# Moving one weight split between engines, joining the scores of two heads, and new filler matmuls in a two-layer decoder trunk

**Trace summary.** The page is one execution under the profiler, slowest core; times in us unless marked ns, Lnnn a source line. Parts: engine busy times, 40 slices in busy tenths (PEclk is TensorE's granted clock), DMA queues, the critical chain, the costliest instruction groups (busy, mean ns, idle before and its releaser), DMA issues.

```text
span 515.2 us, 7369 instructions; the slowest of 8 cores (512.2 to 515.2 us)
## 1 busy us (share of the span) xinstructions
PE 465.1 (90%) x2904; PEld 242.3 (47%) x2904; DVE 434.8 (84%) x500; ACT 335.4 (65%) x357; POOL 115.4 (22%) x88
## 2 busy tenths in 40 slices
PE   1999999997999679989999999699978989999995
PEld 0555555843444356654444433444543444444442
DVE  1957999968788899697869997889997987999993
ACT  4954652464453669868467765779758677878961
POOL 3820794752130359022000000210000101000000
PEclk9999999999699989999999999899998989999999
DMA  7967853020211204998999999989989999999951
GB/s 217 336 204 247 284 199 130 3 92 1 83 36 46 83 5 173 294 292 301 246 328 343 343 342 346 351 263 323 325 283 329 341 345 351 334 336 331 343 204 41
DMA packets 19633, 122.00 MB, mean 237 GB/s; under 512 B 2448, under 2 KB 3600, under 8 KB 6160
## 3 DMA queue, kind: packets, MB, share of 16 engines
q1 hardware_dynamic: 19456, 121.54, 71.1%
q10 hardware_dynamic: 144, 0.00, 0.0%
HBM read 120.88 MB, written 0.52 MB: 236 GB/s over the span
## 4 chain that ended last, share of the span: by engine, by line
PE 49%; DVE 28%; ACT 10%; DMA 8%; issue 4%; POOL 1%; DVEq 0%; POOLq 0%; SPq 0%; ACTq 0%
DVE w_lo L300 14%; PE ps L333 7%; PE ps L335 7%; PE ps L334 7%; DMA w_stage<-weights 6%; ACT w_hi L294 5%; PE ps L582 3%; DVE cum L1364 3%; PE ps L748 2%; PE ps L340 2%; PE ps L342 2%; PE ps L341 2%; PE ps L648 2%; PE ps L646 2%; PE ps L644 2%
## 5 line engine op out<-in xcount | busy, mean ns | idle before, releaser
L300 DVE TENSOR_TENSOR w_lo<-w_stage,w_hi 128x2048 bf16<-128x2048 f32 (+1 forms) x91 | 203.5, 2269 | 22.2 <-ACT w_hi L294 21.8
L294 ACT ACTIVATE w_hi<-w_stage 128x2048 bf16<-128x2048 f32 (+1 forms) x101 | 188.1, 1890 | 22.0 <-DMA w_stage<-weights 21.9
L333 PE MATMUL ps<-w_hi,featT 128*128 128x512 bf16 x256 | 98.8, 386 | 4.5 <-issue 1.6
L335 PE MATMUL ps<-w_hi,featT 128*128 128x512 bf16 x256 | 98.9, 386 | 0.0
L334 PE MATMUL ps<-w_lo,featT 128*128 128x512 bf16 x256 | 98.7, 386 | 0.0
L534 POOL TENSOR_SCALAR small<-small 128x1 f32<-128x1 f32 x4 | 5.5, 1364 | 223.9 <-ACT junk L1162 223.9
L300 POOL TENSOR_TENSOR w_lo<-w_stage,w_hi 128x2048 bf16<-128x2048 f32 x12 | 49.1, 4093 | 18.2 <-ACT w_hi L294 18.0
L333 PEld LDWEIGHTS ps<-w_hi,featT 128*128 128x128 bf16 x256 | 25.4, 99 | 34.4 <-issue 3.7
L1304 DVE TENSOR_SCALAR_CACHE_REDUCE junk<-score,small 128x1024 bf16<-128x1024 f32 x31 | 39.6, 1278 | 1.0
L335 PEld LDWEIGHTS ps<-w_hi,featT 128*128 128x128 bf16 x256 | 25.4, 99 | 31.3 <-issue 1.9
L334 PEld LDWEIGHTS ps<-w_lo,featT 128*128 128x128 bf16 x256 | 25.4, 99 | 27.1 <-issue 1.3
(11 more groups left out here) (206 smaller groups left out, 877.0 us busy)
## 6 DMA issues: line engine op xcount, KB each, us to landing
w_stage<-weights SPq DMA_DIRECT2D x102, 1024.0 KB, 10.5
xT<-xT SPq DMA_DIRECT2D x8, 512.0 KB, 10.1
gain<-gains SPq DMA_DIRECT2D x7, 512.0 KB, 10.3
w_idx<-w_idx SPq DMA_DIRECT2D x8, 194.0 KB, 9.5
sw<-spatial_w SPq DMA_DIRECT2D x1, 1024.0 KB, 10.6
v_gain<-v_rows SPq DMA_DIRECT2D x1, 1024.0 KB, 13.1
v_bias<-v_rows SPq DMA_DIRECT2D x1, 1024.0 KB, 14.7
vis<-hidden SPq DMA_DIRECT2D x1, 512.0 KB, 19.3
```

The lines of the kernel that those rows point to most:

```text
L294: eng.activation(hi, src, ACT.Copy).then_inc(self.hi_done, 1)
L300: eng.tensor_tensor(self.w_lo[SLOT_OF[g]][:, a:b], self.stage[STAGE_OF[g]][:, a:b], self.w_hi[SLOT_OF[g]][:, a:b], ALU.subtract).then_inc( ...
L333: pe.matmul(out, x_hi, hi, start=first, stop=False)
L335: return pe.matmul(out, x_lo, hi, start=False, stop=last)
```

**Timings so far.**

- median of 3 runs (lowest to highest): 515.94 us (515.7 to 528.41)
- the profiled execution's own time: 516.95 us
- its span (slowest core; all 512.2 to 515.2): 515.2 us
- PE busy: 465.1 us, 90%
- DVE busy: 434.8 us, 84%
- ACT busy: 335.4 us, 65%
- POOL busy: 115.4 us, 22%
- low halves on DVE (L300), 91: 203.5 us, 2269 ns each
- low halves on POOL (L300), 12: 49.1 us, 4093 ns each
- high halves on ACT (L294), 101: 188.1 us, 1890 ns each
- idle of PE before L582, the first matmuls: 10.8 us, until POOL w_idx L457
- mean DMA rate: 237 GB/s; in most slices after 218 us 320 to 350 GB/s

**Task.**

```python
for layer in range(2):
    g = norm_gains[layer]
    a = rms_norm(h, g[0])
    if layer == 0:
        proj = a @ w_in_even[0]                       # 1024 -> 2500 columns
        qa, ka, va, qi, ki, wi, qb, kb, vb = split(proj)
        ya = dsa_attention(...)                       # 8 heads, top 256 keys chosen by an indexer
        yb = stick_breaking_attention(qb, kb, vb)     # 8 heads, cumulative sums of log sigmoids
        y = concatenate([ya, yb]) @ w_out_even[0]
    else:
        y = spatial_gating(a, ...)                    # gMLP, 1024 -> 2 x 2048 -> 1024
    h = h + rms_norm(y, g[1])
    f = swiglu(rms_norm(h, g[2]), w_ffn_in[layer], w_ffn_out[layer])   # 1024 -> 2 x 2816 -> 1024
    h = h + rms_norm(f, g[3])
```

**Patch.** GpSimd makes the lows of groups 3 to 15 and the high of group 15 alone. ScalarE makes the highs of 13 and 14, between its operations of the last pair of stick-breaking heads. The score matmuls `z` of the two heads of a pair, which read different halves of the partitions, are issued alternately, ahead of the turns (transposes) of the pair before. The fillers are 20 bf16 matmuls of 512 columns in place of 14 float32 ones of 128, in three portions with two waits between them. Each slice of `w_idx` is loaded ahead of the slice of `xT` of the same `k`.

```diff
-POOL_HIS = (G_F0, G_F0 + 1)
+POOL_HIS = (G_F0 + 2,)
-WARM = 14
+FILL = (8, 8, 4)
...
                 for k in range(KD):
+                    sp.dma_start(self.w_idx[:, k, :], io["w_idx"][:, k, :]).then_inc(self.idx_landed[k], 16)
                     sp.dma_start(self.xT[:, k, :], io["xT"][k]).then_inc(self.x_landed[k], 16)
-                    sp.dma_start(self.w_idx[:, k, :], io["w_idx"][:, k, :]).then_inc(self.idx_landed[k], 16)
...
-                self.pool_los(pool, G_WO + 4, G_WO + 6)
+                self.pool_los(pool, G_F0, G_F0 + 3)
                 pool.wait_ge(q["gain_landed"], 64)
...
-                self.pool_los(pool, G_WO + 6, G_F0 + 14)
+                self.pool_los(pool, G_F0 + 3, G_F0 + 14)
...
-                def z(h):
-                    m, e = h // 2, h % 2
+                def z(m):
                     pe.wait_ge(q["kb_copied"], 2 * m + 2)
-                    if h == 0:
+                    if m:
+                        pe.wait_ge(q["sub_done"], 2 * m)
+                    else:
                         pe.wait_ge(q["va_copied"], NT)
-                        pe.wait_ge(q["q_copied"], 1)
-                    elif h == 1:
+                        pe.wait_ge(q["v_copied"], NT)
                         pe.wait_ge(q["q_copied"], 2)
-                        pe.wait_ge(q["v_copied"], NT)
-                    else:
-                        pe.wait_ge(q["sub_done"], h - 1)
-                    rows = slice(HD * e, HD * (e + 1))
                     for c in range(2):
-                        ins = pe.matmul(self.ps[:, 2 + 2 * e + c, :], self.qb[rows, m, :],
-                                        self.kb[rows, m, c * HALF:(c + 1) * HALF], start=True, stop=True)
-                    ins.then_inc(q["z_ready"], 1)
+                        for e in range(2):
+                            rows = slice(HD * e, HD * (e + 1))
+                            ins = pe.matmul(self.ps[:, 2 + 2 * e + c, :], self.qb[rows, m, :],
+                                            self.kb[rows, m, c * HALF:(c + 1) * HALF], start=True, stop=True)
+                            if c:
+                                ins.then_inc(q["z_ready"], 1)
...
-                    z(2 * m)
+                    z(m)
                     if m:
                         turn(2 * m - 2, 1)
-                    z(2 * m + 1)
-                    if m:
                         turn(2 * m - 1, 0)
                         pv(2 * m - 2)
...
-                def keep_warm():
-                    for _ in range(WARM):
-                        pe.matmul(self.ps[:, 1, 0:P], self.ones[:, :], self.ident[:, :], start=True, stop=True)
+                def filler(n):
+                    moving = self.vis[:, 0:HALF // 2].bitcast(BF16)
+                    for _ in range(n):
+                        pe.matmul(self.ps[:, 1, :], self.ident_bf[:, :], moving, start=True, stop=True)
+                def keep_warm(b):
+                    filler(FILL[0])
+                    pe.wait_ge(q["y_squared"], 2 * b + 2)
+                    filler(FILL[1])
+                    pe.wait_ge(q["hg_done"], QUARTERS * b + 1)
+                    filler(FILL[2])
...
                     if m == PAIRS - 1:
+                        self.his(act, G_F0 + 1)
                         copy_turned(HEADS - 2, 0)
+                        self.his(act, G_F0 + 2)
                     weights(2 * m + 1)
```

More of the change, by code:

```diff
@@ L945, in _ @@
                          lambda i: turn_feat(0, 3) if i == 2 else None)
-                keep_warm()
+                keep_warm(0)
                 out_rows(1, G_D0, NFB, ff_chunk(0), ffn(0, G_F0, 1))
-                keep_warm()
+                keep_warm(1)
                 def turn_uv(j):
@@ L980, in _ @@
                 out_rows(2, G_GO, 8, uv_chunk, lambda i: turn_uv(i + 1) if i in (1, 2) else None)
-                keep_warm()
+                keep_warm(2)
                 out_rows(3, G_D1, NFB, ff_chunk(1), ffn(1, G_F1, 3))
```

**Predicted.** It took each stage to have a different limit, the change touching four. Start 1.2, heads 1.3, loads 2 and fillers 0.5 made 5 us, the first boundary's 0.9 absorbed in the loads: 511.0 us, range 507.5 to 515.5.

**After the run.** Change in run time: -0.92%.

| | before | after |
|---|---|---|
| median of 7 runs | 517.49 us | 513.59 us |
| lowest | 515.7 us | 511.55 us |
| ratio, without the runs named below (95% interval) | | 0.9908 (0.9885 to 0.993) |

The change makes the kernel 0.9% faster, near 4.8 us. The medians are of all runs; the ratio leaves out those in which the cores of a die had a lower clock (527 to 567 us, two before and three after).

What follows compares the result with a forecast made beforehand.

Steps and rivals of the forecast that it cites:

- Fillers: At the first boundary and after, clock of 0.84 over 8 us loses 1.3 us; better filling returns perhaps 0.5 us.
- Loads: After the first boundary: group 15's stage frees near 205 instead of 217.75 us, saving a 3.0 us load; 2 us counted.
- First boundary: VectorE makes one low fewer before scaling the output; about 0.9 of 2.2 us counts, absorbed in the loads.
- Heads: Joined scores bring the next key projection 3 us forward, VectorE takes up only 2; turns 0.2 later, highs 0.3; net 1.3.
- Start: First matmul begins 1 to 1.5 us earlier with the small `w_idx` slice first; indexer, bisection and heads follow: 1.2 us.
- The other side, 517 us: VectorE and loads take up the heads' and stage's gains, fillers hold up turned features, `xT` lands later for ScalarE: 517 us.

**Why the prediction was right in the sum and wrong in its steps.**

The prediction was 511.0 us from a kernel of 516, 5 us or 1.0% less; measured was a ratio of 0.9908, 0.9% or 4.8 us less. Three of its steps missed: the fillers were worth about four times what it said, the earlier load nothing, and the low half ahead of the first boundary twice what it said. Taken back one at a time, the four parts of the change cost 6.5 us together, more than the 4.8 us that the whole gives. So the agreement of the sums is in part luck.

**Main cause.** No one part carries the gain; the two largest by measurement are the new fillers and the group handed to GpSimd, which these runs don't rank. With the new fillers TensorE's clock no longer falls behind the second and the third boundary. Put alone into the kernel before, they gave a ratio of 0.9961 (0.9938 to 0.9983), 2.0 us of 519. Taken out of the whole change, they cost 2.2 us. With the old fillers TensorE stood idle for 3.99 us at the second boundary and then worked at a granted clock of 0.50; with the new ones the longest idle time was 1.84 us and the clock stayed at 1.00. The group handed to GpSimd, taken out of the whole change, costs 1.9 us (0.9944 instead of 0.9908). On the middle core 1.7 us of that are seen at the first boundary, where the way from the output projection to the first scaled next input (`hg`) is 12.69 us with it and 14.38 without. The joined scores and the order of the first loads cost 1.4 and 1.0 us when taken back, and neither is clear of zero.

**Fillers: "returns perhaps 0.5 us".** This term failed by size. It was read from the first boundary, where the way to `hg` took the same time with old and new fillers, with the argument that loads bind soon after. Behind the second boundary the loads don't bind: from 332 to 411 us the low halves on VectorE have 48% of the chain that ended last in the kernel before, and TensorE's weight products 11%, and no load is among its larger pieces. There the old fillers, with the lower clock, stretched the way to the third boundary from 80.7 to 83.0 us; behind the third, from 97.16 to 98.59 us. By these two differences the fillers are worth 2.3 + 1.4 us inside a middle core; 2.0 to 2.2 reach the slowest core's time. The sign was in the page before: the clock line shows an 8 from 322 to 335 us and one from 412 to 425 us. Where the new fillers were put alone into the kernel before, the feed-forward part between the first two boundaries took 1.4 us longer on the middle core, so they may have a price there too; with cores 3 to 4 us apart that is not shown.

**Loads: "so I count 2 us", of 3.0.** The load of group 19 did start 13 us earlier, as said. But the next loads wait for splits that keep their place in ScalarE's and VectorE's order, and by the eighth load the lead was gone: it was issued 17.6 us behind the first boundary's `hg` with the change on one core, 17.0 with the group taken back, and on another core 19.3 with the change and 17.0 in the kernel before. The feed-forward part took 104.1 us with the whole change, 103.6 with the group taken back and 102.9 before it, with a spread of 2 to 3 us by core. So no gain from the loads is seen, where 2 us was counted. What made this part a microsecond longer was not settled. It was longer (103.7 to 105.0 us) on the five cores whose DMA engines had a share of 0.79 to 0.84 and whose TensorE clock was 0.95 to 0.99 from 232 to 265 us; the three with 0.92 to 0.93 and a clock of 1.00 took 101.7 to 102.8. Which of these is the cause no run separates.

**First boundary: 0.9 us, "absorbed in the loads".** It was 1.7 us and it stayed. The 0.9 was reckoned up to the norm's factor, taken as fixed. But that factor waited for the same low: GpSimd's column operation took 2.12 us while VectorE made the fourth low and 0.25 us without it. Removing the low moved both ends of the wait. So the right total of this part (2 us said, 1.9 measured) came from the wrong place, which is luck.

**Heads: 1.3 us net.** Within what was measured, but that is wide: 1.4 us when taken back, not clear of zero, and 0.7 us between the first scores and the cumulative sum of head 6. The scores of pair 1 took 1.99 us together on one core (up to 3.78 on others) where the two heads had taken 3.4 and 3.7. That gave about 1.3 us up to head 2, and pairs 2 and 3 took back 0.6, more than the 0.2 per pair that was named. TensorE's clock was lower there; that this is what took it back was argued, not shown.

**Start: 1.2 us.** Right in size on the middle core, whose first scores' matmul came 1.3 us earlier. On the slowest core of the profiled run it came 0.5 us later (110.5 instead of 110.0), and one run in four with the new order showed no gain; taken back, the order cost 1.0 us, not clear of zero.

**The other side, 517 us.** Of its conditions one came true (the loads took up the early load's lead). The fillers did not hold up the turned features: at the second boundary their first turn came 1.54 us behind the first `hg` before and after, and the way over the first boundary was the same with old and new fillers, 12.69 us. A later `xT` for ScalarE was not seen on the slowest core, where its last copy started at 23.13 us instead of 23.63.

**What to carry to other kernels.**

Size a filler by the wait that it stands in: look at what idle time is left between the last filler and the next real matmul at each place, and split the fillers over the waits, so that the last portion runs right ahead of the real work. When an operation leaves VectorE, look at GpSimd's rows beside it too: a small operation there may be held up by it (2.12 us instead of 0.25 here), and the gain is then more than the chain shows. A load that starts earlier is a gain only if the ones behind it do as well; follow the queue for a whole turn of the ring before counting it, and read the spread over the cores, since the slowest sets the time.

**What the runs showed of the hardware.**

- A GpSimd operation on 128 x 1 took 2.12 us beside a VectorE subtraction of two SBUF tensors and 0.25 us without one, and ended with it. In the kernel before, the same operation took 1.74 and 1.37 us at the next two boundaries.
- After 3.99 us of idle time TensorE's clock was 0.50 (1.2 GHz); after at most 1.85 us it stayed at 1.00 (2.4 GHz) on all 8 cores of the whole change. Over the five profiled runs with the new fillers it fell to 0.93 from 320 to 345 us on 4 of 40 cores; over the three with the old ones it was 0.86 to 0.93 on all 24. Cores with the same 1.84 us of idle time kept the clock or lost it, so the idle time alone doesn't decide it.
- The float32 score matmuls of two heads that read different halves of the partitions took 1.99 us in all when issued alternately; one head's alone had taken 1.98 us in pair 2 before. The Trainium skill (TensorEngine Tiling (Array Packing), "Key Properties") says that different tiles of the array can run matmuls in parallel; the trace agrees.
- With the scores joined, the granted clock from 168 to 186 us was lower (0.62 to 0.82 by core against 0.81 to 0.91 before), and 0.6 of the 1.3 us that the shorter work gave up to head 2 was lost again.
